# Preparing the next attention head in smaller pieces, with key copies and first scores in another place of the order

### What does this kernel compute?

```python
def diff_core(q, k, v, lam, mask):            # q, k: two halves m of 64 channels per head
    s = jnp.einsum('bqhmd,bkhmd->bhmqk', q, k).astype(jnp.float32) * (A_DH ** -0.5)
    if mask is not None:
        s = jnp.where(mask, s, -jnp.inf)
    p = jax.nn.softmax(s, axis=-1)
    a = p[:, :, 0] - lam * p[:, :, 1]
    return jnp.einsum('bhqk,bkhe->bqhe', a.astype(v.dtype), v)

def even_mixer(...):
    z = h @ w_in
    q, k, v, u = jnp.split(z, [A_WIDTH, 2 * A_WIDTH, 3 * A_WIDTH], axis=-1)
    ...                                        # rope on q and k, then diff_core per head
    p, new_pool = pool_mix(u, pool_hist, n_hist, pool_w, pool_scale)
    out = jnp.concatenate([a, p], axis=-1) @ w_out
    return out, k, v, new_pool
```

### Which lines change?

A head's preparation is cut into `key_lo` (one half of the keys' low part per step), `query_lo` and `query_parts`, issued in different steps. The plain copies of the queries (`beside`) go from VectorE to GpSimd for heads 1 to 3. The transfers that double the keys of all three later heads stand ahead of weight unit UO0+4; before, head 3's stood behind two more weights. On GpSimd the load of the residual `H` goes behind two weight splits. The scores of step 0 and their maxima go ahead of the last pool unit, and the exponential of step 0 waits for that unit. Four weight units are split in other steps (`UO_AT`).

```diff
-        UO_AT = {UO0: 5, UO0 + 1: 6, UO0 + 2: 11, UO0 + 3: 13}
+        UO_AT = {UO0: 4, UO0 + 1: 7, UO0 + 2: 10, UO0 + 3: 13}
...
                 if n == UO0 + NR:
-                    for h in range(1, 3):
+                    for h in range(1, A_H):
                         keys_twice(h)
-                if n == UO0 + NR + 2:
-                    keys_twice(3)
                 weight(n)
...
+            def beside(h):
+                if h >= 2:
+                    pool.wait_ge(S("at_s1"), 3 * (h - 1))
+                for m in range(2):
+                    nc.gpsimd.tensor_copy(qs[HALVES[m], h % 2, 2 + m], Q[HALVES[m], h, :]).then_inc(S("q_beside_p"), 1)
+                    pool.wait_ge(S("q_beside_p"), 2 * h + m - 1)
+            beside(1)
...
             for g in range(4):
                 window_mean(g)
+                if g == 1:
+                    beside(2)
+            beside(3)
+            weight_lo(UO0)
+            weight_lo(UO0 + 1)
             pool.wait_ge(S("r_cos"), RQ)
             pool.dma_start(H[:, :, :], io["xf"]).then_inc(S("h_in"), 16)
-            weight_lo(UO0)
-            weight_lo(UO0 + 1)
...
+            def query_parts(h):
+                act.wait_ge(S("r_add"), RK1)
+                if h >= 2:
+                    act.wait_ge(S("at_s1"), 3 * (h - 1))
                 nc.scalar.copy(qs[0:64, h % 2, 0], Q[0:64, h, :])
                 nc.scalar.copy(qs[64:P, h % 2, 1], Q[64:P, h, :]).then_inc(S("q_hi2"), 1)
             split_hi(0)
+            query_parts(0)
+            query_parts(1)
...
+                    if j == 0:
+                        act.wait_ge(S("w_used"), UO0)
...
                 if j % 3 == 0 and j // 3 + 1 < A_H:
                     split_hi(j // 3 + 1)
+                if j % 3 == 2 and j // 3 + 2 < A_H:
+                    query_parts(j // 3 + 2)
...
             for g in range(4):
                 if g == 1:
-                    split_lo(0)
+                    key_lo(0, 0)
+                    key_lo(0, 1)
+                    query_lo(0)
+                if g == 3:
+                    maxima(0)
+                    query_lo(1)
...
-                if j % 3 == 1 and j // 3 + 1 < A_H:
-                    split_lo(j // 3 + 1)
+                if j % 3 and j // 3 + 1 < A_H:
+                    key_lo(j // 3 + 1, j % 3 - 1)
+                if j in (3, 6):
+                    query_lo(j // 3 + 1)
...
             for g in range(4):
+                if g == 3:
+                    scores(0, 0)
+                    scores(0, 1)
                 if g == 2:
...
                 unit(UU + g, PS[:, 4 + g, 0:NU], lambda k: nhi[:, k, U0:KV], lambda k: nlo[:, k, U0:KV])
-            pe.wait_ge(S("u_ev"), 4)
-            pe.wait_ge(S("u_seam"), 4)
```

More of the change, by code:

```diff
@@ L669, in split_hi @@
                 act.wait_ge(S("k_all"), 1 if h < 3 else 2)
-                act.wait_ge(S("r_add"), RQ + h + 1)
                 act.wait_ge(S("w_used"), UO0 if h else UQ + A_H)
-                if h >= 2:
-                    act.wait_ge(S("at_s1"), 3 * (h - 1))
+                if h == 3:
+                    act.wait_ge(S("at_s1"), 6)
                 for m in range(2):
@@ L679, in split_hi @@
                     last.then_inc(S("k_twice0"), 1)
-                if h == 0:
-                    act.wait_ge(S("r_add"), RK1)
+            def query_parts(h):
+                act.wait_ge(S("r_add"), RK1)
+                if h >= 2:
+                    act.wait_ge(S("at_s1"), 3 * (h - 1))
                 nc.scalar.copy(qs[0:64, h % 2, 0], Q[0:64, h, :])
@@ L1017, in _, with key_lo, query_lo @@
                 rope(RQ + h)
-            def split_lo(h):
-                dve.wait_ge(S("k_hi"), 2 * h + 2)
+            def key_lo(h, m):
+                dve.wait_ge(S("k_hi"), 2 * h + m + 1)
                 if h:
                     dve.wait_ge(S("w_used"), UO0)
[L1023 to L1027, removed]
+                if h == 3:
+                    dve.wait_ge(S("at_s1"), 6)
+                rows = slice(64 * m, 64 * m + 64)
+                tt(wlo[rows, AT_SLOT[h] + m], K[rows, h, :], whi[rows, AT_SLOT[h] + m].bitcast(F32), ALU.subtract).then_inc(S("k_lo"), 1)
+            def query_lo(h):
                 dve.wait_ge(S("q_hi2"), h + 1)
@@ L1031, in split_lo, with maxima @@
                     tt(qs[b, h % 2, m], Q[a, h, :], qs[a, h % 2, m].bitcast(F32), ALU.subtract).then_inc(S("q_lo2"), 1)
-                    nc.vector.tensor_copy(qs[a, h % 2, 2 + m], Q[a, h, :]).then_inc(S("q_beside"), 1)
+                    if h == 0:
+                        nc.vector.tensor_copy(qs[a, h % 2, 2 + m], Q[a, h, :]).then_inc(S("q_beside"), 1)
+            def maxima(j):
+                nq, L = AT_TILES[j % 3][1], AT_KEYS[j % 3]
+                for m in range(2):
+                    dve.wait_ge(S(f"at_s{m}"), j + 1)
+                    nc.vector.tensor_reduce(nm[0:nq, j % 2, m:m + 1],
+                                            PS[0:nq, 2 * m:2 * m + 2, :].rearrange("p b n -> p (b n)")[:, 0:L],
+                                            AX_X, ALU.max, negate=True).then_inc(S("at_m"), 1)
             dve.wait_ge(S("w_used"), UQ + A_H)
@@ L1089, in _ @@
                         .then_inc(S("at_r"), 1)
[L1090 to L1096, removed]
+                if 1 <= j < NA:
+                    maxima(j)
                 if 1 <= j <= NA:
@@ L1432, in _, with scores @@
             pe.wait_ge(S("v_ev"), 8)
+            def scores(j, m):
+                h, t = AT_STEPS[j]
+                a, nq = AT_TILES[t]
+                if t == 0 and m == 0:
+                    pe.wait_ge(S("k_lo"), 2 * h + 2)
+                    pe.wait_ge(S("q_lo2"), 2 * h + 2)
+                    if h == 0:
+                        pe.wait_ge(S("k_twice0"), 1)
+                        pe.wait_ge(S("q_beside"), 2)
+                        pe.wait_ge(S("k_mask0"), 2)
+                    else:
+                        pe.wait_ge(S("k_twice"), 32 * h)
+                        pe.wait_ge(S("q_beside_p"), 2 * h)
+                    pe.wait_ge(S("k_mask"), min(2 + h, 4))
+                qcols = slice(a, a + nq)
+                if j:
+                    pe.wait_ge(S(f"at_e{m}"), j)
+                for c in range(2):
+                    w = min(512, AT_KEYS[t] - 512 * c)
+                    ks = slice(512 * c, 512 * c + w)
+                    dst = PS[0:nq, 2 * m + c, 0:w]
+                    nc.tensor.matmul(dst, qs[:, h % 2, m, qcols], whi[:, AT_SLOT[h] + m, ks], start=True, stop=False,
+                                     skip_group_check=True)
+                    last = nc.tensor.matmul(dst, qs[:, h % 2, 2 + m, qcols], wlo[:, AT_SLOT[h] + m, ks], start=False, stop=True,
+                                            skip_group_check=True)
+                last.then_inc(S(f"at_s{m}"), 1)
             for g in range(4):
+                if g == 3:
+                    scores(0, 0)
+                    scores(0, 1)
                 if g == 2:
@@ L1472, in _ @@
             for j in range(NA + 3):
[L1473 to L1503, removed]
+                if 1 <= j < NA:
+                    scores(j, 0)
                 if j >= 2 and j - 2 < NA:
@@ L1506, in _ @@
                     nq, nb = AT_TILES[i % 3][1], (AT_KEYS[i % 3] + P - 1) // P
+                    if i == 0:
+                        pe.wait_ge(S("u_ev"), 4)
+                        pe.wait_ge(S("u_seam"), 4)
                     pe.wait_ge(S("at_comb"), i + 1)
@@ L1514, in _ @@
                     last.then_inc(S("at_tr"), 1)
-                if j < NA:
-                    scores(1)
+                if 1 <= j < NA:
+                    scores(j, 1)
                 if j >= 3:
```

### What did one profiled run look like?

One profiled execution on the slowest core, in us unless ns is written; L12 is line 12 of the kernel. 1 busy time (PEld: TensorE's weight loads), 2 busy tenths in 40 slices (PEclk: granted clock), 3 DMA queues, 4 the chain that ended last, 5 costly groups with the idle time before them and its releaser, 6 DMA issues.

```text
span 782.2 us, 14461 instructions; the slowest of 8 cores (775.1 to 782.2 us)
## 1 busy us (share of the span) xinstructions
PE 695.9 (89%) x4687; PEld 652.0 (83%) x4687; DVE 477.8 (61%) x974; ACT 366.0 (47%) x782; POOL 131.8 (17%) x153
## 2 busy tenths in 40 slices
PE   3899999667689999989999999999849899999995
PEld 3788879555578899989999999998827799999995
DVE  3782115776772768778877777885596415434444
ACT  5755118545663646343454444355866434222222
POOL 1357107681100010100000000000345300000000
PEclk9999999978989999999999999999958999999999
DMA  8832233204201555334445443447720078878800
GB/s 268 224 109 82 79 95 117 80 24 122 55 1 57 161 145 159 110 106 136 136 160 151 132 130 125 138 136 279 245 101 3 1 219 261 263 266 269 276 12 36
DMA packets 29209, 106.95 MB, mean 137 GB/s; under 512 B 3616, under 2 KB 4080, under 8 KB 28624
## 3 DMA queue, kind: packets, MB, share of 16 engines
q1 hardware_dynamic: 27296, 99.18, 39.9%
q0 software_dynamic: 1840, 6.85, 3.2%
HBM read 101.66 MB, written 2.52 MB: 133 GB/s over the span
## 4 chain that ended last, share of the span: by engine, by line
PE 59%; DVE 17%; issue 10%; ACT 6%; DMA 4%; POOL 2%; DVEq 1%; SPq 0%; ACTq 0%; POOLq 0%
PE PS L1339 24%; PE PS L1360 13%; PE PS L1417 6%; PE PS L1631 6%; DVE wlo L917 5%; DVE conv L920 4%; DMA whi<-whi 2%; PE PS L1527 2%; PE PS L1713 2%; DMA wraw<-w 2%; ACT whi L587 2%; PE PS L1577 1%; DVE v1T L917 1%; PE PS L1497 1%; PE PS L1512 1%
## 5 line engine op out<-in xcount | busy, mean ns | idle before, releaser
L917 DVE TENSOR_TENSOR wlo<-wraw,whi 128x1024 fp32r<-128x1024 f32 x90 | 111.2, 1247 | 43.7 <-ACT whi L587 43.7
L1339 PE MATMUL PS<-xhi,whi 128*128 128x322 f32 x368 | 116.1, 316 | 0.0
L1339 PE MATMUL PS<-xhi,wlo 128*128 128x322 f32 x368 | 114.5, 311 | 0.0
L1339 PE MATMUL PS<-xlo,whi 128*128 128x322 f32 x368 | 114.3, 311 | 0.0
L587 ACT CAST whi<-wraw 128x1024 fp32r<-128x1024 f32 x92 | 94.0, 1043 | 25.5 <-PEq L1422 10.7
L1360 PE MATMUL PS<-x,wbig 128*128 128x146 f32 x704 | 91.4, 287 | 0.0
L1360 PEld LDWEIGHTS PS<-x,wbig 128*128 128x128 f32 x704 | 89.2, 190 | 0.0
L1339 PEld LDWEIGHTS PS<-xlo,whi 128*128 128x128 f32 x368 | 69.9, 190 | 0.3
L1339 PEld LDWEIGHTS PS<-xhi,wlo 128*128 128x128 f32 x368 | 69.7, 189 | 0.0
L1339 PEld LDWEIGHTS PS<-xhi,whi 128*128 128x128 f32 x368 | 69.3, 188 | 0.3
L1339 PE MATMUL PS<-hhi,whi 128*128 128x320 f32 x176 | 57.1, 324 | 13.6 <-DVE resid L917 13.2
(11 more groups left out here) (230 smaller groups left out, 1504.5 us busy)
## 6 DMA issues: line engine op xcount, KB each, us to landing
wraw<-w SPq DMA_DIRECT2D x92, 512.0 KB, 3.9
wbig<-w SPq DMA_DIRECT2D x82, 512.0 KB, 4.8
xraw<-xt SPq DMA_DIRECT2D x3, 1024.0 KB, 15.9
whi<-whi SPq DMA_DIRECT2D x6, 256.0 KB, 4.6
resid<-xf POOLq DMA_DIRECT2D x1, 1288.0 KB, 11.5
xraw<-xt SPq DMA_DIRECT2D x2, 512.0 KB, 6.5
out_v<-values POOLq DMA_DIRECT2D x1, 768.0 KB, 8.5
invc<-invc POOLq DMA_DIRECT2D x1, 644.0 KB, 5.3
```

The lines of the kernel that those rows point to most:

```text
L917: return nc.vector.tensor_tensor(dst, a, b, op)
L1339: last = nc.tensor.matmul(dst, w, x, start=start and i == 0, stop=stop and i == 2, skip_group_check=check)
```

### What were the times without the change?

| | before |
|---|---|
| profiled execution, its own time | 783.85 us |
| its span, slowest core | 782.2 us (cores 775.1 to 782.2) |
| PE busy | 695.9 us (89%) |
| DVE (VectorE) busy | 477.8 us (61%) |
| ACT (ScalarE) busy | 366.0 us (47%) |
| POOL (GpSimd) busy | 131.8 us (17%) |
| last pool unit on TensorE (24 matmuls) | 142.2 to 145.9 us |
| scores of step 0 on TensorE | 148.11 to 150.19 us |
| low part of head 1's keys on VectorE, both halves | 3.01 us |
| HBM | 133 GB/s over the span |

### What was expected?

TensorE was taken to bound the whole kernel (busy 89%), but not the changed stretch. 9 + 1.5 + 0.5 - 1 = 10 us, less 1 us for steps VectorE sets, took 783.9 to 775 us, likely 768 to 782.

### Did it help?

The edit saved 0.91% of the run time.

The changed kernel takes 777.26 us, the median of five runs (776.76 to 777.6), against 785.61 us before: a ratio of 0.9909, interval 0.9883 to 0.9936. Against the 783.9 us from which the prediction counted that is 6.6 us; 10 us, less 1, had been forecast.

A forecast was written before the change was run, and what follows sets the result against it.

The forecast's parts named there:

- a copy ended head 3's wait: Change to head 3: first score matmul idles 4.41 us for the key copy, issued only behind two weights.
- a normal pause of 1 to 1.5 us: Changes of head: idle said to remain, since each key half still adds about 1.5 us to a VectorE step.
- 9 of 13.3 us of idle: TensorE before the first scores of heads 1, 2 and 3: 9 us of the 13.3 us idle counted as gone.
- The way to a loss that the prediction named: VectorE limits all six key-half steps, 1.5 us each, returning 9 us; pool-unit wait adds 3 us; kernel takes 787 us.
- the start: Before the last pool unit: TensorE waits 2.4 us, first exponential at about 150.2 instead of 150.68 us; 0.5 us at best.
- the two engines' mutual delay: VectorE and GpSimd slowing each other: 1 us lost.
- The clock: Matmuls behind each pause ran slower, 3.3 us in all; with shorter pauses perhaps half, 1.5 us, comes back.

### Why was the prediction right in its time and wrong in two steps?

The kernel went from 785.61 to 777.26 us (ratio 0.9909); 775 us with a range of 768 to 782 was forecast. The time is right, two of the steps on the way to it are not.

**The main cause.** On a typical core 4.2 us are won between the third pool unit and the output projection, 3.4 of them between head 2's first score and head 3's, 22.09 to 18.70 us. Two things did that. The larger is shown by a run of its own: head 3's key copies no longer stand behind two weights. With that alone in the kernel before, the stretch took 19.74 us, and with the residual's load moved as well 19.97, so it is worth 2.1 to 2.4 us. The other 1.3 us come from the steps inside the stretch, where VectorE's work on head 3's keys and queries got shorter. In the kernel before, both key halves were split in one block that ran beside a weight split of GpSimd and took 4.52 us on all eight cores. In the changed kernel the halves take 1.21 and 1.22 us, because that weight split was put one step later:

```profile
198.52 1.21 DVE L936 TENSOR_TENSOR wlo<-keys,whi 64x1024 fp32r<-64x1024 f32 x1
...
201.41 2.35 POOL L410 TENSOR_TENSOR wlo<-wraw,whi 128x1024 fp32r<-128x1024 f32 x1 [11.78 <-ACT whi L597]
```

With the whole change except the transfers and that later step, the stretch took 20.89 us, and the first half still took 3.4 us beside the split; with the transfers alone the block still took 4.52 us. So it is the later step that removed the collision; how the 1.3 us divide between it and the smaller pieces no run shows. The rest of the change wins another 1.2 us before head 1 and loses 0.5 before head 2. The rest of the kernel's gain is that its slowest core lies 2.7 us behind the median core and not 5.0. Neither half alone is the cause of the measured time: with the transfers alone the kernel took 778.67 us, with everything but the transfers and the later split 778.57 us.

**Right: a copy ended head 3's wait, and its place in the queue was why.** Before, head 3's first score came after 4.41 us of idle that a copy of the keys ended; with that copy ahead of the weights and no other edit, no head 3 waits for a copy, and the kernel takes 781.66 us (0.9964).

**Wrong: that a normal pause of 1 to 1.5 us would remain.** The prediction took 9 of 13.3 us of idle at the three changes of head as gone. Measured in the changed kernel, on its slowest core, are 4.81, 2.50 and 3.34 us, 10.65 together. The cut itself is why. VectorE does its work in order, and the second half of the keys was put into the last step of a head, behind that step's maxima and the combination of the step before. The first scores of the next head need that half and start 0.7 to 0.8 us after it ends. Before, the block delayed the last exponentials; now the half itself comes later than these. With both halves back in one block, and the rest of the change kept, the kernel took 771.57 us, 5.7 us less than the changed one; 3.1 of these lie between the third pool unit and the projection, and part of the rest is clock behind it, where five of its eight cores and one of the changed kernel's ran a stretch of the ConvFFN at 1.00 and not 0.93. So the cut was a loss, covered by the rest: the query copies that went to GpSimd, the query parts taken a step earlier, and the weight splits in other steps. All this with the transfers, without the cut and without the early scores, took 769.4 us in two runs, 9.3 us less than the transfers alone. The way to a loss that the prediction named, VectorE as the limit of all six steps that carry a key half, came true at the three that carry the second one.

**Wrong: reading the slowest core's idle as everybody's.** The prediction counted 13.3 us of idle from one core's trace. They were those of core 6, whose copy for head 2 took 11.46 us beside the residual's load. Core 5, a typical one, had 5.02, 0 and 4.58 us of idle before the three first scores, 9.6 together, and a typical core of the changed kernel (core 3) has 4.72, 2.34 and 3.35 us, 10.4 together. Summed, the idle at the changes of head did not shrink; what was won between heads 2 and 3 is 1.2 us of idle before the first score and the rest inside the steps. So it is luck that a sum made of vanished idle came near the measured time: the gain came from shorter steps and from the slowest core.

**Mis-sized: the start.** The first exponential was forecast 0.5 us earlier. From the end of the third pool unit it came 9.84 us after, against 9.14 us before, so 0.7 us later. The wait ahead of the early scores was 3.0 to 3.5 us on the eight cores, not 2.4, and on half of the cores the scores then ran at the lower clock, their first matmul taking 0.73 us and not 0.45. With those scores back behind the unit it came after 7.72 us, but the kernel's time stayed, 778.24 us.

**Mis-sized: the two engines' mutual delay.** One us was set aside for VectorE and GpSimd slowing each other. On VectorE the keys of heads 1, 2 and 3 took 3.46, 2.46 and 4.52 us before (core 5), 10.4 together, and 8.7 us in the changed kernel, so on the keys this delay shrank.

**The clock.** About 1.5 us were to come back from a higher clock behind shorter pauses. On the two cores shown below the granted clock (1.00 is 2.4 GHz, 0.50 is 1.2 GHz) rose from 0.83 to 0.90 in the stretch before head 1's scores and from 0.80 to 0.87 in the next, but behind head 3 it was 0.95 in both kernels, and that stretch took 35.95 us both times. The views by stretch, core 5 of before and core 3 of the changed kernel (stretch, its length, busy time of TensorE's matmuls, its weight loads, VectorE, ScalarE and GpSimd, granted clock, DMA share, GB/s):

```profile
140.75:166.24 25.49, 13.39 (x57) 9.92 (x56) 20.18 (x33) 9.76 (x17) 19.39 (x25) 0.83 0.19 59
166.24:186.27 20.03, 17.63 (x95) 14.68 (x96) 15.38 (x22) 12.50 (x25) 7.94 (x11) 0.80 0.30 93
186.27:208.49 22.22, 15.21 (x103) 12.22 (x102) 19.16 (x26) 16.81 (x35) 5.35 (x2) 1.00 0.28 72
208.49:244.43 35.94, 32.50 (x225) 29.06 (x225) 16.23 (x25) 18.52 (x38) 0.00 (x0) 0.95 0.09 30
```

```profile
143.92:167.64 23.72, 12.00 (x58) 9.52 (x57) 20.16 (x33) 12.07 (x22) 14.19 (x16) 0.90 0.21 63
167.64:188.28 20.64, 16.67 (x96) 13.57 (x96) 15.98 (x19) 13.27 (x27) 18.03 (x24) 0.87 0.10 26
188.28:206.99 18.71, 14.38 (x102) 12.35 (x102) 15.99 (x20) 13.65 (x27) 5.51 (x4) 1.00 0.23 62
206.99:242.96 35.97, 32.55 (x225) 29.03 (x225) 16.38 (x26) 18.51 (x38) 0.00 (x0) 0.95 0.21 79
```

The third row of each is the main cause: 3.5 us shorter, with VectorE busy 3.2 us less, and no lower clock in either.

**What stays open.** What the later weight split and the smaller pieces are worth each. And why the slowest core came nearer. The residual's load no longer runs beside head 2's copy: with it in its old place, that copy was waited for on one core of eight in the kernel before and on four with only head 3's copy moved; in the changed kernel, with both transfers alone, and with everything but the transfers (where the load starts later all the same), on none. But with only head 3's copy moved, the slowest core of the profiled execution had lost its time elsewhere, in layer 1's attention, where the stretch from the last down projection of layer 0 to the first up projection of layer 1 took 108.5 us instead of 103.1, at a granted clock of 0.68 in that attention against 0.80 on core 1; so did one core of the kernel before, and none of the changed kernel. What sets that wasn't tried.

### What carries over to other kernels?

When work is cut into pieces for an engine that works in order, ask where the last piece lands: ahead of a wait that is there anyway it is free, behind the last maxima it becomes the new wait (without that cut the kernel was 5.7 us faster here). A copy that a later stage needs goes into its queue ahead of loads that aren't needed until later, and a big load doesn't go beside it (2 us). In a kernel timed by its slowest core, compare all cores before one core's idle time is added up. And when a change carries small moves along, as the four weight splits here, look in the traces at what they run beside: the one that seemed a detail took 2 us off VectorE's work on head 3's keys.

### What did the runs show of the hardware?

VectorE and GpSimd hold each other up. Both key halves on VectorE took 2.46 us at 178.74 us in the kernel before, with GpSimd idle, and for the next head 4.53 us beside a weight split of GpSimd:

```profile
202.00 4.53 DVE L917 TENSOR_TENSOR wlo<-keys,whi 64x1024 fp32r<-64x1024 f32 x2
202.44 3.00 POOL L412 TENSOR_TENSOR wlo<-wraw,whi 128x1024 fp32r<-128x1024 f32 x1 [11.12 <-ACT whi L587]
```

The Trainium skill, "Trainium Architecture — The Big Picture", section "What this means for kernel authors", says that on the engines' side of SBUF only the port pair that VectorE and GpSimd share is contended for, as an exclusive lock; the trace agrees, 4.53 us against 2.46.

A copy of keys within SBUF, 256 KB, landed after 3.4 us in the median where the residual's load did not run beside it (the transfers alone), and on core 6 of the kernel before, beside the residual's 1,288 KB that GpSimd had issued, head 2's chain piece lasted 11.46 us. The Trainium skill, "DMA: Bandwidth & Descriptors", section "Issuing engines are not separate DMA queues", says that transfers run on the same 16 DMA engines and interleave whichever engine started them; the trace agrees, 11.46 us against 3.4.
